# Hybrid encoder block: 64-row attention and index products on halves of the array, the mask added in the maximum, one convolution channel group on ScalarE and GpSimd

### What does this kernel compute?

```python
hn = rmsnorm(h, norm_mix_g)
proj = hn @ w_in
glu_val, glu_gate, q, k, v, qi, ki, wi = jnp.split(proj, cuts, axis=-1)
u = glu_val * jax.nn.sigmoid(glu_gate)
u = causal_depthwise_conv(u, conv_w, conv_b)          # 512 channels, 31 taps
u = jax.nn.silu(layernorm(u, conv_norm_g, conv_norm_b))
q, k, qi = rope(...), rope(...), rope(...)            # 8 heads of 64 each
ki = rope(layernorm(ki, ...))                         # one head of 64
# dsa_attention: index scores choose 256 keys per query, then softmax over those
s_idx = einsum('bqhs,bqh->bqs', relu(einsum('bqhd,bsd->bqhs', qi, ki)), wi)
sel = top_k(where(admitted, s_idx, -inf), 256)
p = softmax(q . k[sel] * 64 ** -0.5);  a = p @ v[sel]
h = h + concat([u, a]) @ w_out
h = h + moe_ffn(rmsnorm(h))                           # top 4 of 32 experts
return rmsnorm(h, norm_final_g)
```

### What was edited?

- **Products of 64 rows.** `ki_pad` and `q_pad` go. A pair of heads lies on partitions 0 to 63 and 64 to 127, and each head's product takes its half (`[r:r + HD]`), the two of a pair one behind the other, into different banks of PSUM. This holds for the index products, the first and the second pass. PSUM is shared out again: the index products have four slots where they had two, the first pass three.
- **The mask in the maximum.** The first pass has no product for the mask; one VectorE instruction reads logits and mask, adds, and takes the maximum.
- **Channel group 0 of the convolution.** ScalarE multiplies the 31 shifted rows by their taps, GpSimd adds them up, both during the gating stage and the projection of V, which now comes before K and Q. VectorE keeps 93 steps in place of 124, in an order that goes round the three groups, each waiting for the step of its own group three back instead of the one just before. 28 (before: 40) stand ahead of the first pass, none (before: 28) inside it, and 65 (before: 56) inside the second.
- **Second pass in bands.** Two heads and two key tiles are taken as a group. The convolution's mean is taken in band 6 of 0 to 7 (before: after head 13 of 0 to 15), and VectorE divides two heads after it has done a band's convolution steps.

```diff
-CONV_AHEAD = {False: (0, 10, 10), True: (40, 2, 8)}
+CONV_AHEAD = {False: (0, 16, 16), True: (28, 4, 13)}
+BANDS = 2 * PAIRS
+PRODUCTS_AFTER = [0, 0, 4, 4, 4, 4, 4, 4]
...
-        ki_pad = [at(KT + 10752, [SEQ]), at(QT + 12288, [SEQ])]
+        ki2 = at(KT + 10752, [SEQ])
...
+        conv_acc = [cslot[0][:, PAD:PAD + SEQ], at(QT, [SEQ]), at(QT + 8192, [SEQ]), at(QT + 12288, [SEQ])]
+        conv_prod = conv_acc[1:]
...
+            def products():
+                act.wait_ge(s_padz, 1 + CC)
+                act.wait_ge(s_convp, 16 * N_CONV)
+                act.wait_ge(s_acc, NT * HEADS)
+                act.wait_ge(s_u, 2)
+                w = convw[:, 0, :]
+                nc.scalar.activation(conv_acc[0], cslot[1][:, 0:SEQ], ACT.Identity, scale=w[:, 0:1], bias=convb[:, 0:1]
+                                     ).then_inc(s_cpr, 1)
+                for k in range(1, TAPS):
+                    if k >= 4:
+                        act.wait_ge(s_pconv, k - 3)
+                    nc.scalar.activation(conv_prod[k % 3], cslot[1][:, k:k + SEQ], ACT.Copy, scale=w[:, k:k + 1]
+                                         ).then_inc(s_cpr, 1)
+                    yield
...
             def index_products(causal):
-                for i in range(NT * HEADS):
-                    t, h = i // HEADS, i % HEADS
-                    if i >= 2:
-                        pe.wait_ge(s_relu, i - 1)
-                    for n, k0, w in key_parts(t, causal):
-                        last = nc.tensor.matmul(ps[:, 4 + 2 * (i % 2) + n, 0:w], qiT[:, h // 2, t * P:t * P + P],
-                                                ki_pad[h % 2][:, k0:k0 + w], start=True, stop=True)
-                    last.then_inc(s_idx, 1)
+                for i in range(0, NT * HEADS, 2):
+                    t, pair = i // HEADS, i % HEADS // 2
+                    parts = key_parts(t, causal)
+                    for n, k0, w in parts:
+                        for e in range(2):
+                            if n == 0 and i >= 4:
+                                pe.wait_ge(s_relu, i + e - 3)
+                            r = HD * e
+                            mm = nc.tensor.matmul(ps[:, 2 * ((i + e) % 4) + n, 0:w], qiT[r:r + HD, pair, t * P:t * P + P],
+                                                  ki2[r:r + HD, k0:k0 + w], start=True, stop=True)
+                            if n == len(parts) - 1:
...
             def logits_a(causal):
+                pe.wait_ge(s_tpv, J_M)
+                pe.wait_ge(s_raw, 5 * NT)
                 for t in range(NT):
+                    parts = key_parts(t, causal)
+                    for i in range(t * HEADS, t * HEADS + HEADS, 2):
+                        pair = i % HEADS // 2
+                        for n, k0, w in parts:
+                            for e in range(2):
+                                if n == 0 and i + e >= 3:
+                                    pe.wait_ge(s_mx, i + e - 2)
+                                r = HD * e
+                                mm = nc.tensor.matmul(ps[:, 2 + 2 * ((i + e) % 3) + n, 0:w], qT[r:r + HD, pair, t * P:t * P + P],
+                                                      kT[r:r + HD, pair, k0:k0 + w], start=True, stop=True)
+                                if n == len(parts) - 1:
+                                    mm.then_inc(s_la, 1)
...
-                    for h in range(HEADS):
-                        i = t * HEADS + h
-                        if i >= 2:
-                            pe.wait_ge(s_mx, i - 1)
-                        for n, k0, w in key_parts(t, causal):
-                            bank = ps[:, 4 + 2 * (i % 2) + n, 0:w]
-                            nc.tensor.matmul(bank, identb, maskq[t][:, k0:k0 + w], start=True, stop=False)
-                            last = nc.tensor.matmul(bank, q_pad[h % 2][:, h // 2, t * P:t * P + P],
-                                                    kT[:, h // 2, k0:k0 + w], start=False, stop=True)
-                        last.then_inc(s_la, 1)
+                pe.wait_ge(s_mx, NT * HEADS)
...
-            def logits_b(i, g, kt, skip):
-                n, h = g // HEADS, g % HEADS
-                bank = ps[:, 4 + i % 4, skip:512]
-                if i >= 4:
-                    pe.wait_ge(s_exp, i - 3)
-                q0, q1 = 512 * n + skip, 512 * n + 512
-                nc.tensor.matmul(bank, identb, maskT[:, kt, q0:q1], start=True, stop=False)
-                nc.tensor.matmul(bank, headrow[:, h, :], negmaxT[:, q0:q1], start=False, stop=False)
-                nc.tensor.matmul(bank, kT[:, h // 2, kt * P:kt * P + P], q_pad[h % 2][:, h // 2, q0:q1],
-                                 start=False, stop=True).then_inc(s_lb, 1)
...
+            def logits_b(g, units):
+                for u, (band, kt, skip) in enumerate(units):
+                    n, pair = band // PAIRS, band % PAIRS
+                    q0, q1 = 512 * n + skip, 512 * n + 512
+                    for e in range(2):
+                        bank = ps[:, 4 + 2 * u + e, skip:512]
+                        if g:
+                            pe.wait_ge(s_exp, 4 * g - 3 + 2 * u + e)
+                        nc.tensor.matmul(bank, identb, maskT[:, kt, q0:q1], start=True, stop=False)
+                        nc.tensor.matmul(bank, headrow[:, 2 * pair + e, :], negmaxT[:, q0:q1], start=False, stop=False)
+                for u, (band, kt, skip) in enumerate(units):
+                    n, pair = band // PAIRS, band % PAIRS
+                    q0, q1 = 512 * n + skip, 512 * n + 512
+                    for e in range(2):
+                        r = HD * e
+                        nc.tensor.matmul(ps[:, 4 + 2 * u + e, skip:512], kT[r:r + HD, pair, kt * P:kt * P + P],
+                                         qT[r:r + HD, pair, q0:q1], start=False, stop=True).then_inc(s_lb, 1)
...
                 logits_a(causal)
-                blocks = second_pass(causal)
-                by_head = [[(i, *b) for i, b in enumerate(blocks) if b[0] == g] for g in range(2 * HEADS)] + [[]]
-                for g in range(2 * HEADS + 1):
-                    ahead, behind = by_head[g], by_head[g - 1] if g else []
-                    for x in range(NT):
-                        if x < len(ahead):
-                            logits_b(*ahead[x])
-                        if x < len(behind):
-                            weigh_v(*behind[x], behind[-1][2])
-                    if g == 13:
-                        pe.wait_ge(s_conv, CC)
-                        conv_stat(False)
-                    if g == 14:
-                        conv_stat(True)
+                groups = groups_of(causal)
+                last_kt = {band: kt for units in groups for band, kt, _ in units}
+                for g in range(len(groups) + 1):
+                    if g < len(groups):
+                        logits_b(g, groups[g])
+                        band, kt = groups[g][0][0], groups[g][0][1]
+                        if band == BANDS - 2 and kt == 2:
...
+                            conv_stat(False)
+                        if band == BANDS - 2 and groups[g + 1][0][0] == BANDS - 1:
+                            conv_stat(True)
+                    if g:
+                        weigh_v(g - 1, groups[g - 1], last_kt[groups[g - 1][0][0]])
...
+            def add_products():
+                for k in range(1, TAPS):
+                    pool.wait_ge(s_cpr, k + 1)
+                    if k >= 2:
+                        pool.wait_ge(s_pconv, k - 1)
+                    nc.gpsimd.tensor_tensor(conv_acc[0], conv_acc[0], conv_prod[k % 3], ALU.add).then_inc(s_pconv, 1)
+                    yield
...
                 def conv_steps():
-                    for c in range(CC):
-                        src, dst = cslot[c + 1], conv_out(c)
-                        w = convw[:, c, :]
-                        link(V.tensor_scalar(dst, src[:, 0:SEQ], w[:, 0:1], convb[:, c:c + 1], ALU.mult, ALU.add))
-                        yield
-                        for k in range(1, TAPS):
-                            ins = V.scalar_tensor_tensor(dst, src[:, k:k + SEQ], w[:, k:k + 1], dst, ALU.mult, ALU.add)
-                            link(ins)
-                            if k == TAPS - 1:
-                                V.tensor_copy(kis2, kis1).then_inc(s_conv, 1)
+                    done = 0
+                    for k in range(TAPS):
+                        for c in range(1, CC):
+                            src, dst, w = cslot[c + 1], conv_acc[c], convw[:, c, :]
+                            if done == 0:
+                                dve.wait_ge(s_pconv, TAPS - 1)
+                            if k == 0:
+                                V.tensor_scalar(dst, src[:, 0:SEQ], w[:, 0:1], convb[:, c:c + 1], ALU.mult, ALU.add
+                                                ).then_inc(s_conv, 1)
+                            else:
+                                dve.wait_ge(s_conv, done - (CC - 2))
```

(131 more changed lines are left out.)

57 lines of the change are left out of this document (32 added, 25 removed).

### What did one profiled run look like?

How to read it: one execution, slowest core, us unless ns; L and a number is a source line. 1 busy time by engine, 2 the same in 40 slices (tenths; PEclk the granted TensorE clock), 3 DMA queues, 4 the chain that set the end, 5 groups by cost and what they waited for, 6 DMA issues and landing times.

```text
span 2566.5 us, 38230 instructions
## 1 busy us (share of the span) xinstructions
PE 2400.4 (94%) x15454; PEld 1974.5 (77%) x15454; DVE 1338.3 (52%) x2903; ACT 418.6 (16%) x931; POOL 560.9 (22%) x541
## 2 busy tenths in 40 slices
PE   7899999598999959999999999999999999999990
PEld 5444444244544559999999999999999999999990
DVE  5489999898964353344333333333333333343325
ACT  5250111102331111111111111111111111111111
POOL 0000325300000012233232232232232242232310
PEclk9899999799999969999999999999999999999995
DMA  6000100001004269989899898888888788787823
GB/s 172 34 33 0 66 1 1 5 1 66 1 0 127 82 218 338 330 313 322 307 315 319 298 313 299 299 307 293 287 311 296 268 310 287 277 307 241 298 87 140
DMA packets 226471, 511.26 MB, mean 199 GB/s; under 512 B 33296, under 2 KB 33680, under 8 KB 226256
## 3 DMA queue, kind: packets, MB, share of 16 engines
q1 hardware_dynamic: 204544, 449.31, 50.6%
q0 software_dynamic: 21744, 59.40, 6.4%
HBM read 474.72 MB, written 33.95 MB: 198 GB/s over the span
## 4 chain that ended last, share of the span: by engine, by line
PE 74%; DVE 22%; issue 2%; ACT 1%; DMA 1%; DVEq 0%; SPq 0%; ACTq 0%
PE ps L834 40%; PE ps L842 20%; DVE arena L1705 7%; DVE arena L1733 6%; PE ps L764 3%; PE ps L1394 3%; PE ps L1430 3%; DVE arena L1802 2%; PE ps L1478 1%; DVE arena L1765 1%; PE ps L802 1%; PE ps L749 1%; PE ps L1524 1%; DMA arena<-in_x 1%; DVE arena L1162 0%
## 5 line engine op out<-in xcount | busy, mean ns | idle before, releaser
L834 PE MATMUL ps<-arena 128*128 128x128 f32 (+8 forms) x8192 | 1031.0, 287 | 7.5 <-issue 7.5
L834 PEld LDWEIGHTS ps<-arena 128*128 128x128 f32 x8192 | 1014.5, 191 | 12.4 <-issue 7.5
L842 PE MATMUL ps<-arena 128*128 128x128 f32 (+8 forms) x4096 | 508.9, 286 | 0.0
L842 PEld LDWEIGHTS ps<-arena 128*128 128x128 f32 x4096 | 505.9, 191 | 0.0
L1068 DVE TENSOR_SCALAR arena<-ps,arena 128x128 f32<-128x128 f32 (+8 forms) x256 | 93.8, 366 | 574.1 <-PE ps L834 574.1
L611 POOL DMA_INDIRECT h_scratch<-arena x151 | 162.1, 1074 | 850.9 <-DVE arena L1059 814.7
L593 POOL DMA_INDIRECT arena<-xn_scratch,arena x151 | 144.2, 955 | 541.2 <-DVE arena L909 466.5
L682 ACT ACTIVATE arena<-arena 128x128 f32<-128x128 f32 (+8 forms) x256 | 82.6, 322 | 963.6 <-DVE arena L1068 959.6
L1394 PE MATMUL ps<-arena 128*128 128x512 f32 (+1 forms) x640 | 237.6, 529 | 1.2 <-ACT arena L1307 1.2
L1052 DVE STREAM_TRANSPOSE arena<-arena 128x320 f32<-128x320 f32 (+2 forms) x128 | 62.4, 489 | 333.1 <-ACT arena L691 332.6
L1394 PEld LDWEIGHTS ps<-arena 128*128 128x128 f32 x640 | 109.9, 190 | 114.4 <-issue 112.4
(11 more groups left out here) (269 smaller groups left out, 1787.3 us busy)
## 6 DMA issues: line engine op xcount, KB each, us to landing
arena<-in_w_gate_up SPq DMA_DIRECT2D x128, 2048.0 KB, 14.6
arena<-in_w_down SPq DMA_DIRECT2D x32, 4096.0 KB, 15.7
arena<-in_w_in SPq DMA_DIRECT2D x6, 2048.0 KB, 8.1
arena<-in_x SPq DMA_DIRECT2D x16, 512.0 KB, 6.3
xn_scratch<-arena SPq DMA_DIRECT2D x9, 512.0 KB, 2.6
h_scratch<-arena SPq DMA_DIRECT2D x9, 512.0 KB, 3.6
arena<-in_w_out SPq DMA_DIRECT2D x1, 4096.0 KB, 14.2
arena<-h_scratch SPq DMA_DIRECT2D x8, 512.0 KB, 6.7
```

Source lines behind the costliest of these rows:

```text
L834: last = nc.tensor.matmul(ps[:, j % 3, a * CAP:a * CAP + w], w_gu[j // 4][:, k, a, c:c + P], xgT[:, k, 0:w], start=(k == 0), stop=(k == KD ...
L842: return nc.tensor.matmul(ps[:, 3 + f % 4, 0:w], w_dn[it.down][:, k, P * f:P * f + P], hT[:, k, 0:w], start=(k == 0), stop=(k == FJ - 1))
```

### What were the times without the change?

| | before |
|---|---|
| median of 3 runs | 2569.33 us (2567.96 to 2569.72) |
| the profiled execution's own time | 2568.33 us |
| its span | 2566.5 us |
| granted TensorE clock over the span | 0.967 |
| PE busy | 2400.4 us (94%) |
| VectorE (DVE) busy | 1338.3 us (52%) |
| ScalarE (ACT) busy | 418.6 us (16%) |
| GpSimd (POOL) busy | 560.9 us (22%) |

### What happened to the run time?

New time over old: 0.9902, so faster.

The kernel takes 2543.82 us after the change (4 runs, 2541.24 to 2544.2) against 2569.52 us before on the same chip (4 runs): a ratio of 0.9902, 95% interval 0.989 to 0.9915, or 25.7 us less.

What follows compares the result with a forecast made beforehand. The prediction took the first 780 us as the bound: TensorE in the index stage, VectorE in the bisection, both in the first pass, mostly VectorE in the second. 10 + 38 - 15 and a few us gave some 30 us: 2540 us, range 2516 to 2562.

Steps and rivals of the forecast that it cites:

- the steps ahead of the first pass: Ahead of the first pass: 12 fewer convolution steps return about as much as the bisection loses; a few us net gain.
- Index stage: Index stage: TensorE's 66.3 us shrink with two half-height products side by side, until VectorE's summing rules; gain 10 us.
- Bisection: Bisection: 30 GpSimd adds of some 2.5 us each beside it make the short linked steps lose 15 to 20 us.
- masks later: After the bisection: masks come later, but 12 fewer steps ahead of the first pass return about as much.
- First pass: First pass: about 95 us before; only VectorE's 64 maxima remain, about 55 us; gain 38 us.
- Second pass: Second pass: VectorE sets the pace, 124 us to the mean become 131 us, and bands lengthen the tail; loss about 15 us.
- that sum: Second pass to the mean: 56 steps and 13 heads make 124 us before; 65 steps and 12 heads 131 us now.
- Two products at once: Index stage: two half-height products run side by side on TensorE, shrinking its 66.3 us there.
- The way to the other side: Second pass at TensorE's lower clock, 150 us lengthened beyond the gain; bisection 30 us or more longer; about 2590 us; slower 0.10.

### Why the prediction held, and which of its terms did not

**The outcome and its main cause.** The change made the kernel 25.7 us faster (2569.5 to 2543.8 us), inside the range of 2516 to 2562 us and 4 us from the 2540 us that were forecast. The main cause lies in the first pass of attention and just ahead of it. Before, VectorE (64 maxima and 28 convolution steps) and TensorE (a mask product and a full-height product a block) were both near their limit there: from 504 to 556 us TensorE was busy for 98% of the time and VectorE for 88%. The change took the steps from the one and most of the work from the other. From the first maximum to the first division it went from 106.3 to 77.7 us; fewer steps ahead of it (65.1 us for 40, 43.6 us for 28) gave another 21.5 us. Neither half is enough alone:

| kernel | total, us | first maximum to first division, us |
|---|---|---|
| before | 2569.5 | 106.3 |
| before, its 28 steps in the first pass left out | not comparable | 98.9 |
| after | 2543.8 | 77.7 |
| after, 31 steps put back there | 2561.7 | 107.2 |
| after, mask put back on TensorE | 2573.1 | 111.7 |
| after, halves one after the other in the index stage and the first pass | 2560.0 | 91.6 |

Each part taken back by itself costs 16 to 29 us, together more than twice the gain: they are not terms of a sum but conditions of one stage.

That the total came within 4 us is partly luck, as errors of opposite sign met. Against the forecast the first pass won 9 us less and the second lost 3 us more; the bisection, the masks and the steps ahead of the first pass, which the sum took together for a few us, won 8.6 us (5.5 and 7.4 us lost, 21.5 us won).

**Index stage, forecast 10 us.** It won 10.7 us. The reason was half right. I put it down to two half-height products side by side; with TensorE taking the heads of one half one after the other, so that neighbours share it, the bisection still began at 174.28 us, against 181.08 us before and 170.43 us after. So 3 to 4 us are overlap. The other 7 us came without it (0.6 us of them because the stage began earlier); four PSUM slots instead of two are the likeliest reason, which no run tried by itself.

**Bisection, forecast 15 to 20 us lost to GpSimd's adds, and masks later.** The adds did cost that: from the first round to the last it took 186.8 us with channel group 0 back on VectorE, and 201.5 to 207 us with the adds. (An add took 2.0 us, not the 2.5 I took.) But against the kernel before (196.0 us) only 5.5 us were lost in the profiled execution of the changed kernel and about 11 us in three edits of it with the same bisection. The likely reason, which no run tried by itself, is that projecting V first moves the rotation of K, GpSimd's other work, to a later time: from 300 to 350 us GpSimd was busy for 27.75 us before and for 12.21 us after. That half I had not counted. Part of it comes back in the masks, now written beside those rotations: 61.1 us for 53.7. The Trainium skill, "SBUF — State Buffer", section "Who interferes with whom", says that VectorE and GpSimd share a pair of ports, held for a whole instruction, and that a VectorE `tensor_scalar` can need it, but not the form that writes out its accumulator. The trace agrees: the 8-column `tensor_scalar` went from 0.17 to 1.9 us beside adds of 2.0 us, and the pass that counts the scores of a row, which writes its accumulator, stayed at 1.28 us.

**First pass, forecast 38 us.** It won 28.7 us. The step that failed is the stage's size: I took 95 us before and 64 maxima of 55 us after as all of it. The maxima took 91.3 us before and 59.4 us after, and 18.3 us (before: 15.0) passed from the last of them to the first division. The maxima were not what set the pace for the first quarter. TensorE had waited for VectorE since 468 us and ran at the lower clock when it came back (window | us, busy us of PE, PEld, DVE, ACT, POOL | granted clock, DMA share, GB/s, after the change):

```profile
477.00:480.00 3.00, 3.00 (x15) 2.33 (x16) 1.57 (x14) 0.28 (x1) 0.00 (x0) 0.50 0.00 0
480.00:484.00 4.00, 4.00 (x16) 2.75 (x12) 2.42 (x12) 0.00 (x0) 0.00 (x0) 0.50 0.00 0
...
488.00:490.00 2.00, 2.00 (x7) 1.28 (x6) 1.30 (x7) 0.00 (x0) 0.00 (x0) 0.50 0.02 4
490.00:492.00 2.00, 2.00 (x9) 0.67 (x8) 1.50 (x6) 0.34 (x1) 0.00 (x0) 0.69 0.00 0
```

The first three tiles took 15.4 us (476.6 to 492 us), and VectorE's own work in them is 8 x (0.21 + 0.35 + 0.48) = 8.3 us by the distance from one maximum to the next where it does not wait (0.21, 0.35 and 0.48 us at 128, 256 and 384 keys). The difference of 7 us is what TensorE at 1.2 GHz cost by this estimate; no run had these tiles at the full clock. The prediction had the lower clock only in its way to a slower kernel, and for the second pass.

**Second pass, forecast 15 us lost.** It lost 18.0 us from the first division to the last (47.9 to 29.9 us of lead). The pace to the mean was VectorE's, as said: 119.7 us before, 122.4 after, a loss of 2.7 us where I had 7, because a step now takes 1.20 us and not 1.32 (43.14 us for 36 steps in the chain). The counts of that sum were off as well: from the first division to the mean there are 54 steps and 12 heads before (I had 56 and 13) and 61 steps and 12 heads after (I had 65 and 12), as the first steps stand ahead of the first division. That the bands make the tail longer was right, and too small: 52.9 us from the mean to the last division before, 68.2 us after, 15 us more, where 8 were left of my 15. TensorE stood idle for 40 us ahead of the mean, with a granted clock of 0.50 from 640 to 677 us, and had bands 6 and 7 still to do; and band 7 shares banks with band 6. With the mean taken four key tiles later this stretch shrank by 5.0 us.

**Two products at once.** The forecast took it that two half-height products run side by side, and they do: in the second pass 8 records of 512 columns (four products) take 1.70 us, where the full-height product took 0.86 us for 2 (one product). That is twice the rate. The rows, first after the change, then before:

```profile
691.57 1.70 PE ps L1543 x8
```

```profile
731.12 0.86 PE ps L1501 x2
```

The Trainium skill, "TensorE: Matmul & The Clock Gate", section "Part 3: Packing small matmuls — row/col tiling", describes this overlap for products on distinct groups of rows; the trace agrees, in f32 and for two halves. It bought no time in the second pass up to the mean, where VectorE sets the pace.

**The way to the other side** was a lower clock through the second pass that costs TensorE more than the gain, 2590 us. The clock did fall (0.82 from 600 to 660 us, 0.81 from 660 to 720 us), but mostly in a stretch where TensorE only waited. It cost some 1 us on the mean, 9.94 us for 8.78.

### What carries over to other kernels?

When two engines share a stage and both are near their limit, price the stage as the slower of the two after each part of a change, not as a sum of parts; here taking VectorE's steps away alone won 7 us of 29. Before moving work to an idle GpSimd, look at what VectorE does beside it: here small `tensor_scalar` instructions in a linked chain paid up to one GpSimd instruction each. And a barrier (here the mean) should stand behind the work of TensorE that doesn't need it, and two bands that share a PSUM bank are one serial chain. Check which clock TensorE has when it comes back from a wait: here the first tiles of a stage ran at half of it.

### What did the runs show of the hardware that was not expected?

- How long TensorE keeps the lower clock after an idle stretch differed from 4 to 26 us at the same point of the kernel. Before, it came back at 496.2 us and had the full clock from 500 us; after, back at 477.0 us and full at about 491 us, though the profile calls it busy throughout; with the mask on TensorE, back at 481.2 us and full at about 503 us; with the halves one after the other, back at 484.2 us and full at about 510 us. The clock was at 0.50 in all four at the start. What decides it no run shows.
- A chain of f32 multiply-adds of 128x1024 on VectorE runs at 1.32 us a step when each waits for the one before, and at 1.20 us when three accumulators take turns, though the record of one is 1.28 us in both.
- A maximum that also adds a second operand from SBUF costs VectorE the same 1.22 us for 128x1024 from PSUM as the plain one.
- The same bisection beside the same GpSimd adds took 201.5 us in one execution and 206.8 to 207.0 us in three others of kernels that differ only elsewhere. What decides it no run shows.
